# One gate unit in place of two in each HGRN2 round, and four more gate tiles by the block products

## What was changed

An HGRN2 round keeps one unit in place of two. There are thus 14 units in all in place of 18, and the 4 tiles that lose theirs are made by two more pairs of block products (29 pairs in place of 27). In the round, the scores come first, then the transposes of the keys, then the unit's opening; the rest of the unit follows the second product with the state. `hg_scores_done` is now signalled behind the transposes. VectorE weights the next round's keys (`hg_keys`) behind the mean squares in place of ahead of them. ScalarE splits the next weights ahead of the inverse decays and keeps one gate tile.

```diff
@@ -36,7 +36,7 @@
 
 LEAD, ROUND = 2, 2
 M_HG = LEAD
-M_ML = M_HG + TT * ROUND
+M_ML = M_HG + TT
 GATES = M_ML + TT * ROUND
 FIRST_GATE = 2 * KT - GATES
 NU_I, NU_V, NU_UP, NU_OUT = 8, 8, 16, 24
@@ -900,21 +900,20 @@
             ket, sa, sb_, on = map(heads, (hg_ket, hg_sa, hg_sb, hg_on))
             at_ = hg_blocks
             for i in range(TT):
-                m = M_HG + ROUND * i
-                unit_opens(gate_u(m), m, m % 2)
+                m = M_HG + i
                 pe.wait_ge(hg_prepared, i + 1)
-                pe.wait_ge(hg_out_kept, i + 1)
+                pe.wait_ge(hg_new_state, i + 1)
                 if i == 0:
                     pe.wait_ge(cm_evac, 2 + LEAD)
                 for h in range(HG_H):
-                    pe.transpose(hT_[:, h, :], ke[:, h, :], ident[:, :])
-                pe.wait_ge(hg_new_state, i + 1)
+
+                    for c, rows in enumerate(CHUNK_ROWS):
+                        pe.matmul(hA_[rows, h, 0:CHUNK], ki[:, h, rows], qd[:, h, rows], start=True, stop=True)
+                pe.wait_ge(hg_out_kept, i + 1)
                 for h in range(HG_H):
-
-                    for c, rows in enumerate(CHUNK_ROWS):
-                        mm = pe.matmul(hA_[rows, h, 0:CHUNK], ki[:, h, rows], qd[:, h, rows], start=True, stop=True)
+                    mm = pe.transpose(hT_[:, h, :], ke[:, h, :], ident[:, :])
                 mm.then_inc(hg_scores_done, 1)
-                unit_goes_on(gate_u(m), m, m % 2)
+                unit_opens(gate_u(m), m, m % 2)
                 pe.wait_ge(k_end_copied, i + 1)
                 pe.wait_ge(hg_scores_copied, i + 1)
                 if i == 0:
@@ -945,10 +944,9 @@
                     return mm
 
                 by_state(0, sa).then_inc(hg_update1, 1)
-                unit_opens(gate_u(m + 1), m + 1, (m + 1) % 2)
                 pe.wait_ge(hg_mid_state, i + 1)
                 by_state(1, sb_).then_inc(hg_out_done, 1)
-                unit_goes_on(gate_u(m + 1), m + 1, (m + 1) % 2)
+                unit_goes_on(gate_u(m), m, m % 2)
                 pe.wait_ge(hg_normed, i + 1)
                 for h in range(HG_H):
                     mm = pe.transpose(hT_[:, h, :], on[:, h, :], ident[:, :])
@@ -1393,7 +1391,7 @@
                     act.activation(tile, tile, ACT.Copy, scale=prm[:, gain:gain + 1]).then_inc(in_act, 1)
                 if g in (W_F, W_G, W_O):
                     act.wait_ge(in_act, tile_steps(g, m) + 2)
-                act.dma_start(gates_d[0, m, :, :] if g == W_GA else proj_d[g, m, :, :], tile).then_inc(tile_stored[s], 16)
+                act.dma_start(gates_d[m // KT, m % KT, :, :] if g == W_GA else proj_d[g, m, :, :], tile).then_inc(tile_stored[s], 16)
 
             def in_interval(r, k):
 
@@ -1479,14 +1477,13 @@
 
             def hg_step(i, last):
 
-                m = M_HG + ROUND * i
-                split_gate(m + 1)
+                m = M_HG + i
                 act.wait_ge(hg_scores_done, i + 2)
                 act.copy(hg_blocks, hA_[:, :, 0:CHUNK]).then_inc(hg_scores_copied, 1)
                 act.copy(heads(hg_ket), hT_).then_inc(k_end_copied, 1)
                 if not last:
                     hg_decay(i + 1)
-                gate_tile(m, gate_a)
+                split_next(m)
                 if not last:
                     hg_inverse(i + 1)
                 act.wait_ge(hg_out_done, i + 2)
@@ -1499,8 +1496,7 @@
                     act.copy(wg_hi, wg_raw).then_inc(act_step, 1)
                 else:
                     hg_forward(i + 1)
-                split_next(m + 1)
-                gate_tile(m + 1, gate_a)
+                gate_tile(m, gate_a)
                 act.wait_ge(hg_out_kept, i + 2)
                 act.copy(ya_hi[:, :, i * P:(i + 1) * P], heads(hg_y)).then_inc(y_hi, 1)
 
@@ -2323,12 +2318,12 @@
                 dve.wait_ge(hg_update1, i + 1)
                 dve.wait_ge(hg_mid_state, i + 1)
                 hg_state(hg_sa, hg_sb, 1, hA_).then_inc(hg_new_state, 1)
-                if not last:
-                    hg_keys(i + 1)
                 dve.wait_ge(hg_squares, i + 1)
                 dve.tensor_reduce(ss[:, 0:8], heads(hg_sb), AX.X, ALU.add).then_inc(hg_sums, 1)
                 dve.wait_ge(hg_sums, i + 1)
                 dve.tensor_scalar(ms[:, 0:8], ss[:, 0:8], 1.0 / P, EPS, ALU.mult, ALU.add).then_inc(hg_ms_ready, 1)
+                if not last:
+                    hg_keys(i + 1)
                 if last:
                     dve.wait_ge(act_step, 2)
                     dve.tensor_tensor(wg_lo, wg_raw, f32(wg_hi), ALU.subtract).then_inc(wg_split, 1)
```

## What the kernel has to compute

```python
h = rms_norm(x, norm_mix_pre)
proj = h @ w_in + b_in
(hg_q, hg_f, hg_i, hg_g, ml_qk, ml_v, ml_o, ml_ig, ml_fg, gate_a, gate_b) = split(proj)
# HGRN2, by head and chunk; f = lb + (1 - lb) * sigmoid(hg_f), b = cumsum(log f)
q_dec, k_inv, k_end = q * exp(b), k * exp(-b), k * exp(b_last - b)
o = tril(q_dec @ k_inv.T) @ v + q_dec @ S_prev
S = exp(b_last) * S_prev + k_end.T @ v
y_a = head_rms_norm(o) * silu(hg_g)
merged = sigmoid(gate_a) * (y_a @ w_up_a) + sigmoid(gate_b) * (y_b @ w_up_b)
```

## Where the time went without the edit

| what | value |
|---|---|
| time, median of 3 runs | 2743.32 us (2743.26 to 2744.5) |
| the profiled execution's own time | 2745.84 us |
| its span | 2744.2 us |
| TensorE busy | 2712.1 us (99%) |
| VectorE busy | 2025.9 us (74%) |
| ScalarE busy | 1355.3 us (49%) |
| GpSimd busy | 372.8 us (14%) |
| TensorE's part of the chain that ended last | 96% |
| mean granted clock of TensorE | 0.998 |

### Its profile

How to read it: one execution, slowest core, us unless ns; L and a number is a source line. 1 busy time by engine, 2 the same in 40 slices (tenths; PEclk the granted TensorE clock), 3 DMA queues, 4 the chain that set the end, 5 groups by cost and what they waited for, 6 DMA issues and landing times.

```text
span 2744.2 us, 39339 instructions
## 1 busy us (share of the span) xinstructions
PE 2712.1 (99%) x14403; PEld 2316.4 (84%) x14403; DVE 2025.9 (74%) x2338; ACT 1355.3 (49%) x1699; POOL 372.8 (14%) x438
## 2 busy tenths in 40 slices
PE   8999999999999999999989999999999999999998
PEld 6888888888888888888878888888888888888887
DVE  7788888886755444433688787878787888787888
ACT  4365555555633322223565555555555555555554
POOL 1000000000110110000001222222222222222213
PEclk9999999999999999999999999999999999999999
DMA  5344444446343334445624888788888888888876
GB/s 179 115 142 127 141 127 141 128 144 219 97 142 111 96 124 140 138 141 181 213 79 161 188 174 164 166 187 171 164 169 184 170 164 172 183 169 165 174 166 245
DMA packets 463023, 429.71 MB, mean 157 GB/s; under 512 B 14914, under 2 KB 359110, under 8 KB 460120
## 3 DMA queue, kind: packets, MB, share of 16 engines
q1 hardware_dynamic: 401144, 300.98, 36.2%
q0 software_dynamic: 51424, 108.72, 22.8%
q10 hardware_dynamic: 10368, 18.88, 1.8%
HBM read 315.28 MB, written 113.25 MB: 156 GB/s over the span
## 4 chain that ended last, share of the span: by engine, by line
PE 96%; DVE 2%; ACT 1%; issue 1%; DMA 1%; POOL 0%; SPq 0%; DVEq 0%; POOLq 0%; ACTq 0%
PE ps L1134 20%; PE ps L877 13%; PE ps L1140 10%; PE ps L881 7%; PE ps L1040 6%; PE ps L1173 5%; PE ps L1174 5%; PE ps L1175 5%; PE ps L760 4%; PE ps L761 4%; PE ps L762 4%; PE ps L732 2%; PE ps L720 2%; PE ps L738 2%; PE ps L741 1%; PE ps L723 1%
## 5 line engine op out<-in xcount | busy, mean ns | idle before, releaser
L1956 POOL DMA_DIRECT2D down_sums<-arena x304 | 261.2, 966 | 907.7 <-ACT arena L1691 883.2
L2578 DVE TENSOR_TENSOR sum_ring<-quads 128x1024 f32<-128x1024 f32 x164 | 201.0, 1226 | 169.5 <-PE ps L1140 136.9
L1647 ACT CAST op_ring<-sum_ring 128x1024 fp32r<-128x1024 f32 x164 | 172.9, 1054 | 270.1 <-DVE sum_ring L2578 270.1
L2000 DVE TENSOR_TENSOR w_lo<-raw,w_hi 128x2048 fp32r<-128x2048 f32 x72 | 164.9, 2290 | 154.0 <-ACT w_hi L1274 152.6
L1134 PE MATMUL ps<-hl,op_ring 128*128 128x512 f32 x1064 | 266.1, 392 | 2.7 <-ACT hl L1625 1.6
L1134 PEld LDWEIGHTS ps<-hl,op_ring 128*128 128x128 f32 x1064 | 193.3, 189 | 39.0 <-ACT hl L1625 1.8
L1274 ACT CAST w_hi<-raw 128x2048 fp32r<-128x2048 f32 x73 | 139.3, 1908 | 157.9 <-PE ps L762 105.9
L1691 ACT COPY arena<-ps 128x512 f32<-128x512 f32 x320 | 178.5, 584 | 52.9 <-PE ps L1175 42.8
L2592 DVE TENSOR_TENSOR op_ring<-sum_ring,op_ring 128x1024 fp32r<-128x1024 f32 x164 | 199.9, 1219 | 5.0 <-ACT op_ring L1647 5.0
L1134 PE MATMUL ps<-h,op_ring 128*128 128x512 f32 x792 | 197.9, 392 | 1.6 <-ACT h L1625 1.3
L1173 PE MATMUL ps<-op_ring,act_hi 128*128 128x512 f32 x480 | 187.6, 391 | 0.1
(11 more groups left out here) (394 smaller groups left out, 6031.4 us busy)
## 6 DMA issues: line engine op xcount, KB each, us to landing
down_sums<-arena POOLq DMA_DIRECT2D x320, 256.0 KB, 6.6
quads<-in_w_in SPq DMA_DIRECT2D x108, 512.0 KB, 4.4
quads<-in_ffn_w_gate SPq DMA_DIRECT2D x88, 512.0 KB, 4.8
quads<-in_ffn_w_up SPq DMA_DIRECT2D x88, 512.0 KB, 4.8
quads<-in_ffn_w_down SPq DMA_DIRECT2D x88, 512.0 KB, 8.2
raw<-in_w_in SPq DMA_DIRECT2D x34, 1024.0 KB, 5.6
raw<-in_w_out SPq DMA_DIRECT2D x24, 1024.0 KB, 5.1
projections<-arena ACTq DMA_DIRECT2D x40, 256.0 KB, 3.2
```

What stands on the lines that cost most here:

```text
L1647: act.copy(op_hi[slot], src).then_inc(op_hi_ready, 1)
L1956: pool.dma_start(dst, src, accum_op=ALU.add).then_inc(acc_added[s], 16)
L2578: dve.tensor_tensor(sum_of(i, pos), quads[:, a, :], quads[:, b, :], ALU.subtract if q in (M7, M6) else ALU.add).then_inc(weights_summed, 1)
```

## Measured

Run time stayed within half a per cent, up by 0.32%.

The changed kernel takes 2752.81 us (median of 7 runs, 2751.49 to 2754.3) against 2744.02 us of the kernel before in the same comparison (7 runs, 2743.26 to 2745.11): a ratio of 1.0032, with a 95% interval of 1.0022 to 1.0042. It is slower by 8.8 us. The forecast was 2749.3 us in a range of 2745 to 2753.5 us.

What follows compares the result with a forecast made beforehand. The prediction took TensorE to set the time where the change acts. Its terms, +39.1 - 43.6 + 10.4 = +5.9 us, gave 2749.3 us, with a range of 2745 to 2753.5 us.

Steps and rivals of the forecast that it cites:

- The two more pairs of block products: Ahead of the first unit that runs alone: two added pairs of seven products, 14 x 2.79 = 39.1 us more.
- The four units: In the HGRN2 rounds: four gate units taken out, 4 x 10.91 = 43.6 us less.
- the waits that give some of it back: In the HGRN2 rounds: without the second unit as cover, new waits of TensorE give back 10.4 us in all.
- TensorE's waits for the middle state: In the three rounds that prepare a next one: TensorE waits some 2.1 us each for VectorE's state, 6.4 us.
- the ends of the rounds: Scores follow the turned outputs at once, keys ahead of VectorE's normalising: perhaps 0.5 us in each of three rounds.
- the late mask of the last round: In the last round: GpSimd's gate loads now delay the mask, about 1.5 us.
- a bank at the start: In the first round: a wait of about 1 us for a bank.
- The strongest way to the other side: VectorE takes the middle state early enough, or its preparation starts earlier: only 2 to 3 us given back, about 2741 us.

## Looking back

### Why the prediction was near, and which term it lacked

The main cause: the second gate unit of an HGRN2 round was not only work, it was the cover for ScalarE's and VectorE's preparation of the next round, which in VectorE's program stands ahead of the middle state (the state between a round's two chunks). TensorE needs that state to go on. Taken out, it gave back 30.4 us of TensorE's time in the four rounds and not its own 43.6 us, while the same four tiles cost 39.0 us as block products. The 13.2 us between 43.6 and 30.4 are 10.2 us of new waits and 3.0 us of matmuls at a lower clock. With VectorE's preparation of later rounds cut to a small part of its columns, and nothing else changed, the kernel took 2743.3 us in place of 2752.8, which is the time of the kernel before within the interval of the ratio (0.9987 to 1.0006).

- **The two more pairs of block products, forecast at +39.1 us.** Right: the first unit that runs alone starts 39.0 us later. The block products run on TensorE without a gap, so two more pairs cost their full time.
- **The four units, -43.6 us, and the waits that give some of it back, +10.4 us.** Right, as a sum and nearly piece by piece. Forecast were 6.4 us for TensorE's waits for the middle state in three rounds, 1.5 us at the ends of the rounds, 1.5 us for the late mask of the last round and 1 us for a bank at the start; the trace has 6.6, 1.4, 1.5 and 0.9 us. That the total came out to 0.1 us is partly luck: of the 1.4 us, 0.4 us stood at the end of the last round, where none was forecast.
- **The step that failed: the sum had no term for TensorE's clock.** It took every matmul at the length that the rows of before show, where the engine is hardly ever idle. At two of the three waits of about 2 us for the middle state the granted clock fell to 0.50, the lower of its two levels (1.2 GHz), for some 3 us: in the first round 16 matmuls behind the wait took 5.5 us in place of 3.9, and in all rounds the slow matmuls cost 3.0 us. With these waits filled with unused matmuls the clock stayed at 1.00 through the rounds, and the time fell by 3.0 us to 2749.8 us; in the two traces the first projection behind the mLSTM rounds came only 1.8 us earlier. The Trainium skill, page "TensorE: Matmul & The Clock Gate", section "What's actually happening", states that the engine's clock follows how busy it has lately been, at the full or half rate alone, and that how many matmuls run slow at a kernel's start differs from run to run. The trace agrees on the rates: the windows of 1 us inside a slow stretch show 0.50, those well ahead of it and behind it 1.00. Here the clock varies in the middle of a kernel too, with two falls at three like waits.
- **The size of the miss.** Forecast was +5.9 us, measured +8.8 us, and the 2.9 us between are about the missing term. The time itself was 3.5 us off, as the kernel before took 2744.0 us here and 2743.3 us in the runs that the forecast started from (+5.9 on 2743.3 is 2749.2; the 2749.3 us named is 0.1 more). The forecast gave slower by over 0.2% a chance of 0.53 against 0.42 for no such difference, so the direction was hardly more than an even bet.
- **The strongest way to the other side**, that only 2 to 3 us would be given back and the time be about 2741 us, did not come about: in VectorE's program the scans, which follow ScalarE's logarithm, stand ahead of the middle state, and in the first round the preparation ended at 709.1 us, where the state began. A program with the middle state ahead of the scans was not tried.
- **The order of scores and transposes** was not the cause: with the transposes put ahead of the scores again the kernel took 2754.35 us, against 2752.8 us with the new order. The new place of the keys' weighting on VectorE was not undone by itself, but with it kept and the scans cut short the loss was gone.

### What to carry to other kernels

Work that is woven into a chain of other engines is worth less than its own length when it is taken out: subtract what it covered, stretch by stretch, before comparing with what the work costs elsewhere. A wait of TensorE can cost more than its length, because the matmuls behind it may run at half the clock (here 3.0 us beside 6.6 us of such waits); keep a term for it in the sum where a change opens waits like these. A cheaper way to make a tile (19.5 us for two tiles as block products, 21.8 us as two units) may still lose when the dearer way stands in time that was needed as cover.

### What was not expected of the hardware

A wait of TensorE of 2.02 us was followed by a granted clock of 0.50, and a longer one (2.27 us) one round later was not. The changed kernel's seven executions spread over 2.8 us (2751.49 to 2754.3), with mean granted clocks of 0.996 to 0.998; the ten with the wait filled spread over 1.6 us, at 0.998 to 0.999. Such a fall also came and went between executions in a part that no change touched: at 1380 to 1390 us, early in the feed-forward network, the profiled execution of the kernel before shows 0.87 and the one with the wait filled 0.83, while the one of the changed kernel stays at 1.00 from 1370 to 1400 us.

GpSimd's root of eight columns took 1.67 us in the first three rounds before and 2.58 us in those after, where VectorE's weighting of the keys (two instructions of 1.22 us, each with two operands in SBUF) now runs at the same time. In the last round, beside a subtraction on VectorE with two such operands, it took 2.57 us in both kernels. The Trainium skill, page "SBUF — State Buffer", section "SBUF: two separate sides", states that GpSimd and a VectorE operation with two SBUF inputs share a pair of ports that one of them holds for a whole instruction. The trace agrees for the root: begun 0.2 us behind the first weighting, it ends 1.5 us behind the end of that one (718.7 and 717.2 us), which is about its length alone. The second weighting took 1.22 us like the first while the root ran, so the trace shows no hold by the root. In this kernel it cost TensorE at most the 0.6 us ahead of the turned outputs.
